# A hybrid decoder layer on one core: reordered VectorE, ScalarE and GpSimd work in the recurrence

**Profiler page.** One profiled execution on the slowest core, in us unless ns is written; L12 is line 12 of the kernel. 1 busy time (PEld: TensorE's weight loads), 2 busy tenths in 40 slices (PEclk: granted clock), 3 DMA queues, 4 the chain that ended last, 5 costly groups with the idle time before them and its releaser, 6 DMA issues. The chain is left out here.

```text
span 1907.9 us, 29776 instructions
## 1 busy us (share of the span) xinstructions
PE 1789.9 (94%) x10212; PEld 1488.6 (78%) x10212; DVE 1394.7 (73%) x2780; ACT 1028.0 (54%) x2223; POOL 562.1 (29%) x865
## 2 busy tenths in 40 slices
PE   5999999999989889878999999999999998999999
PEld 3778888888867767757888888887777776788887
DVE  6955466777758878867455577776799885977987
ACT  3522225777756757743212387777576674343442
POOL 1000026676713324310002377673243331000000
PEclk9999999999999999999999999999999999999999
DMA  9372332222163423546341421223533246368342
GB/s 362 133 243 83 116 113 81 76 71 84 38 225 99 123 89 117 156 156 256 106 155 67 147 66 38 73 82 122 177 116 112 80 153 219 129 236 287 123 171 88
DMA packets 175876, 255.94 MB, mean 134 GB/s; under 512 B 13040, under 2 KB 105584, under 8 KB 168304
## 3 DMA queue, kind: packets, MB, share of 16 engines
q1 hardware_dynamic: 175728, 254.05, 39.8%
HBM read 179.95 MB, written 74.06 MB: 133 GB/s over the span
## 5 line engine op out<-in xcount | busy, mean ns | idle before, releaser
L934 PE MATMUL bank<-ob_hi,oa_hi 128*128 128x512 f32 x448 | 176.7, 395 | 11.7 <-DVE ob_lo L2289 7.5
L934 PE MATMUL bank<-wq_hi,h_hi 128*128 128x384 f32 x512 | 177.7, 347 | 1.7 <-DVE u L2094 1.7
L934 PE MATMUL bank<-ob_lo,oa_hi 128*128 128x512 f32 x448 | 175.6, 392 | 0.0
L934 PE MATMUL bank<-ob_hi,oa_lo 128*128 128x512 f32 x448 | 175.6, 392 | 0.0
L934 PE MATMUL bank<-wq_hi,h_lo 128*128 128x384 f32 x512 | 172.6, 337 | 0.0
L934 PE MATMUL bank<-wq_lo,h_hi 128*128 128x384 f32 x512 | 172.5, 337 | 0.0
L1401 ACT ACTIVATE g_hi<-g_raw 128x2048 fp32r<-128x2048 f32 x35 | 67.0, 1915 | 195.3 <-PE bank L934 167.4
L1573 ACT ACTIVATE sm<-sm,neg_m 128x257 f32<-128x257 f32 x256 | 127.3, 503 | 18.3 <-DVE neg_m L2159 18.3
L2653 POOL TENSOR_TENSOR k_out<-b_cum 128x512 f32<-128x512 f32 x32 | 39.0, 1220 | 307.4 <-DVE b_cum L2124 307.4
L1907 DVE TENSOR_TENSOR g_lo<-g_raw,g_hi 128x2048 fp32r<-128x2048 f32 x35 | 80.7, 2305 | 62.0 <-ACT g_hi L1401 62.0
L2595 POOL TENSOR_TENSOR ang<-pos_f,freq 128x256 f32<-128x256 f32 x2 | 1.2, 617 | 417.3 <-DVE g_lo L1907 417.3
(11 more groups left out here) (284 smaller groups left out, 5379.3 us busy)
## 6 DMA issues: line engine op xcount, KB each, us to landing
g_raw<-in_w_in SPq DMA_DIRECT2D x24, 1024.0 KB, 6.2
o_lower<-mixed_cols SPq DMA_DIRECT2D x32, 512.0 KB, 5.3
rq_raw<-in_w_in SPq DMA_DIRECT2D x56, 256.0 KB, 3.0
nat_rows<-u SPq DMA_DIRECT2D x48, 256.0 KB, 2.5
raw<-in_w_in SPq DMA_DIRECT2D x8, 1536.0 KB, 6.6
o_upper<-in_w_out SPq DMA_DIRECT2D x24, 512.0 KB, 7.7
wa<-in_w_ada SPq DMA_DIRECT2D x8, 1024.0 KB, 11.9
g_q<-gate_cols SPq DMA_DIRECT2D x64, 128.0 KB, 2.6
```

The lines of the kernel that those rows point to most:

```text
L934: mm = pe.matmul(dst, a, b, start=(first and m == 0), stop=(last and m == 2), **more)
```

**Old kernel.**

- median of 3 runs: 1911.31 us (1910.04 to 1911.66)
- profiled execution: 1910.04 us; its span 1907.9 us
- busy: TensorE, VectorE, ScalarE, GpSimd: 94%, 73%, 54%, 29% of the span
- mean granted TensorE clock: 0.985
- DMA: 255.94 MB, 134 GB/s on average

**Reference program.**

```python
h = rms_norm(x, norm_w) * (1 + scale) + shift
f = lower + (1 - lower) * sigmoid(f_in)            # forget gate of the recurrence
k, logf = 1 - f, log(f)
b = cumsum(logf, axis=chunk)
q_dec, k_inv, k_out = q * exp(b), k * exp(-b), k * exp(b_last - b)
a = where(causal, q_dec @ k_inv.T, 0)              # inside a chunk
u = k_out.T @ v                                    # what a chunk adds to the state
S_next = exp(b_last)[..., None] * S + u
o = a @ v + q_dec @ S
y = x + gate * (concat(attention, rms_norm(o) * silu(g)) @ w_out)
```

**Change tried.** The slots of x move one place earlier, and so do the pieces of the gate. The squares of x leave their places in front of the decays: one place is now behind the decays of half b, one at the end of a pass. On VectorE, P2's split goes ahead of the forget gate of half a; the sums T1 and T2 of the weights go to the end of the pass before; the mix of half b of the head before and the SiLU gate go behind the forget gate of half b; the carry of the states of half a goes ahead of the scan of half b; in the last pass the splits for what follows the recurrence change places. GpSimd's roots follow the squares.

```diff
--- before.py
+++ after.py
@@ -399,7 +399,7 @@
 
             return 20 * n + kind[0] + kind[1] * c + 1
 
-        X_SLOTS = [(1, 2)] + [(h, slot) for h in range(2, 7) for slot in range(3)]
+        X_SLOTS = [(1, 1), (1, 2)] + [(h, slot) for h in range(2, 6) for slot in range(3)] + [(6, 0), (6, 1)]
 
         def x_half_at(s, h, slot):
 
@@ -410,18 +410,10 @@
             half = x_half_at(s, h, slot)
             return half // 2 if half is not None and half % 2 == 0 else None
 
-        def x_block_first(s, h):
-
-            return x_block_at(s, h, 1)
-
-        def x_block_second(s, h):
-
-            return x_block_at(s, h, 2) if x_block_at(s, h, 2) is not None else x_block_at(s, h + 1, 0)
-
         def gate_at(s, h, place_):
 
-            piece = 2 * (h - 1) + place_ - 1
-            return piece if s + 1 == SEGS and 0 <= piece < 8 else None
+            piece = 2 * (h - 1) + place_
+            return piece if s + 1 == SEGS and piece < 8 else None
 
         def w_use(s, index):
 
@@ -741,6 +733,7 @@
                     load_x(1)
                 else:
                     sp.dma_start(gate_bc[:], b_gate).then_inc(gate_in, 16)
+                    load_gate(0)
                 for h in range(1, RHEADS):
                     a, b = 2 * h - 1, 2 * h
                     last = h + 1 == RHEADS
@@ -1263,7 +1256,7 @@
                 half = x_half_at(s, h, slot)
                 if half is not None:
                     transpose_half(half)
-                if s + 1 == SEGS and slot == 0 and h in (3, 5):
+                if s + 1 == SEGS and slot == 2 and h in (2, 4):
                     gate_row(h // 2 - 1)
 
             def rec_head(s, h):
@@ -1651,7 +1644,7 @@
 
             def x_squares(s, t):
 
-                at = [2 * h - (3, 2, 1)[slot] for h in range(1, RHEADS) for slot in range(3)
+                at = [2 * h - (2, 2, 1)[slot] for h in range(1, RHEADS) for slot in range(3)
                       if x_block_at(s, h, slot) is not None]
                 return NBLK + 2 * sum(1 for i in at if i <= t) if s + 1 < SEGS else 0
 
@@ -1686,11 +1679,13 @@
                 decays(s, t)
                 rest_decays(s, t)
 
-            def square_next(m, gates):
-
-                if m is not None:
-                    act.wait_ge(rgs_ok, gates)
-                    square_block(m)
+            def square_next(s, h, late):
+
+                for slot in (2,) if late else (0, 1):
+                    m = x_block_at(s, h, slot)
+                    if m is not None:
+                        geq(act, rgs_ok, s * REC_T + 2 * h - (1 if late else 2) + 1)
+                        square_block(m)
 
             def rec_head(s, h):
                 a, b = 2 * h - 1, 2 * h
@@ -1703,7 +1698,6 @@
                 copy_product(s, h, P1)
                 rec_hi(s, h, P6)
                 chain_end(s, a)
-                square_next(x_block_first(s, h), s * REC_T + a)
                 rec_hi(s, h, P5)
                 mix_squares(s, b - 2)
                 gate_tanh(s, a)
@@ -1714,9 +1708,9 @@
                 forget_log(s, b)
                 copy_product(s, h, P5)
                 rec_hi(s, h, P7)
-                square_next(x_block_second(s, h), s * REC_T + b)
                 chain_end(s, b)
                 mix_copy(s, b - 2)
+                square_next(s, h, True)
                 if last and s + 1 < SEGS:
                     weights_hi(GU * (s + 1), 0)
                 if last and s + 1 == SEGS:
@@ -1727,6 +1721,7 @@
                 if not last:
                     rec_hi(s, h + 1, P1)
                     keys_copy(s, b)
+                    square_next(s, h + 1, False)
                 elif s + 1 < SEGS:
                     hi_a11(s + 1)
                     keys_copy(s, b)
@@ -1771,6 +1766,7 @@
                 rec_hi(s, 1, P1)
                 gate_tanh(s, 0)
                 keys_copy(s, 0)
+                square_next(s, 1, False)
                 for h in range(1, RHEADS):
                     rec_head(s, h)
                 if s + 1 < SEGS:
@@ -2424,17 +2420,19 @@
                     dve.scalar_tensor_tensor(r_mix[b][:, q, :], bank[7][:, tokens(q)], o_rinv[:, q:q + 1],
                                              rg_w[b][:, q, :], ALU.mult, ALU.mult).then_inc(rmix_ok, 1)
 
...
@@ -2446,52 +2444,52 @@
             def rec_head(s, h):
                 a, b = 2 * h - 1, 2 * h
                 last = h + 1 == RHEADS
+                rec_lo(s, h, P2)
                 forget_gate(s, a)
                 carry(s, b - 2)
-                rec_lo(s, h, P2)
-                rec_t1_t2(s, h)
                 forget_sums(s, a)
                 rec_lo(s, h, P6)
                 copy_slot(s, h - 1, 2)
+                normalize_next(s, h, False)
                 gate_place(s, h, 0)
                 decay_q(s, a)
                 add_c11(s, h)
                 rec_lo(s, h, P5)
                 rec_t4(s, h)
-                mix(s, b - 2)
-                rec_gate(s, a)
                 scores_copy(s, a)
                 rec_lo(s, h, P3)
                 forget_gate(s, b)
-                normalize_next(x_block_first(s, h))
+                mix(s, b - 2)
                 rec_t3(s, h)
+                rec_gate(s, a)
+                copy_slot(s, h, 0)
+                rec_lo(s, h, P7)
+                carry(s, a)
                 forget_sums(s, b)
-                copy_slot(s, h, 0)
-                carry(s, a)
-                rec_lo(s, h, P7)
                 add_c12(s, h)
                 decay_q(s, b)
                 rec_lo(s, h, P4)
                 copy_slot(s, h, 1)
                 gate_place(s, h, 1)
                 if last and s + 1 < SEGS:
-                    weights_lo(GU * (s + 1), 0)
-                elif last:
-                    out_lo(0, 0, 0)
+                    modulate_a11(s + 1)
                 add_c22(s, h)
-                normalize_next(x_block_second(s, h))
-                if last and s + 1 < SEGS:
-                    modulate_a11(s + 1)
+                normalize_next(s, h, True)
                 mix(s, a)
                 scores_copy(s, b)
                 rec_gate(s, b)
                 if not last:
                     rec_lo(s, h + 1, P1)
+                    rec_t1_t2(s, h + 1)
+                elif s + 1 < SEGS:
+                    weights_lo(GU * (s + 1), 0)
+                    lo_a11(s + 1)
+                else:
+                    out_lo(0, 0, 0)
 
             def rec_into_dense(s):
                 t, n = REC_T - 1, GU * (s + 1)
                 forget_gate(s, t)
-                lo_a11(s + 1)
                 carry(s, t - 1)
                 forget_sums(s, t)
                 decay_q(s, t)
@@ -2525,6 +2523,7 @@
                 if s + 1 == SEGS:
                     dve.memset(g_ones[:], 1.0)
                 rec_lo(s, 1, P1)
+                rec_t1_t2(s, 1)
                 rec_gate(s, 0)
                 scores_copy(s, 0)
                 for h in range(1, RHEADS):
...
```

More of the change, by code:

```diff
@@ L2425, in mix, with normalize_next @@
                                              rg_w[b][:, q, :], ALU.mult, ALU.mult).then_inc(rmix_ok, 1)
-            def normalize_next(m):
-                if m is not None:
-                    normalize_half(m)
+            def normalize_next(s, h, late):
+                for slot in (2,) if late else (0, 1):
+                    m = x_block_at(s, h, slot)
+                    if m is not None:
+                        normalize_half(m)
             def copy_slot(s, h, slot):
@@ L2666, in output_root, with root_next @@
                 inverse_root(o_rinv, o_var, o_ss, RK, orinv_ok, 2 * T)
-            def root_next(m):
-                if m is not None:
-                    root_half(m)
+            def root_next(s, h, late):
+                for slot in (2,) if late else (0, 1):
+                    m = x_block_at(s, h, slot)
+                    if m is not None:
+                        root_half(m)
             def recurrence(s):
@@ L2676, in recurrence @@
                 meet(pool, rec_phase(s))
+                root_next(s, 1, False)
                 for h in range(1, RHEADS):
@@ L2679, in recurrence @@
                     decayed_keys(s, a)
-                    root_next(x_block_first(s, h))
                     output_root(s, b - 2)
                     decayed_keys(s, b)
-                    root_next(x_block_second(s, h))
+                    root_next(s, h, True)
                     output_root(s, a)
+                    if h + 1 < RHEADS:
+                        root_next(s, h + 1, False)
                 decayed_keys(s, REC_T - 1)
```

**Estimate beforehand.** The prediction took TensorE, busy 94% of the span, to bound the kernel. Gains of 21 us less charges of 8 and 2 us made about 11 us net, so 1900 us, 8 times in 10 between 1888 and 1913.

**After the run.** Slower: a run takes 1.1% more time than it did.

The kernel became slower: 1932.61 us median (1930.98 to 1935.39) against 1911.13 us, a ratio of 1.0114 with a 95% interval of 1.0097 to 1.0132.

What follows compares the result with a forecast made beforehand.

Steps and rivals of the forecast that it cites:

- 21 us of gains: TensorE's waits in the two recurrences and the seam: 8 us squares, 8 copy of P5, 2 states, 3 seam.
- 10 us of charges: Costs set against the gains: 8 us for the later scan of half b, 2 us for two loads of x.
- no term for the early places: Recurrences: no charge for earlier slots of x and gate pieces, save 2 us for two loads at a head's end.
- two loads of x: End of a head in the recurrences: loads that now press on the square there, charged 2 us.
- the scan behind the carry: Half b in each of 14 heads: later scan charged 0.6 us each, 8 us, with squares gone from that chain.
- strongest counter-case: Later scan costs each of 14 heads about 1.7 us, 24 us against 21 gained, time 1914 us; slower had chance 0.14.
- The slack that it counted: Half b: GpSimd's last product ended at 659.81 us, TensorE came at 660.73, leaving 0.92 us of slack.
- the squares: Before the chunk products: squares moved behind the decays remove two waits, the longest 4.1 us, gaining about 8 us.
- the copy of P5: ScalarE's copy in the recurrences: forget gate now precedes mix and SiLU gate, gaining 8 of 10.7 us of wait.
- earlier states: Carried states in the recurrences come a little earlier, gaining 2 us; their wait was 5.1 us.
- the seam into the second dense part: After the recurrence: splits moved ahead give about 3 us.

**Why the prediction was wrong.**

The forecast was 1900 us, 11 us faster, from 21 us of gains and 10 us of charges; the kernel took 1932.6 us, 21.5 us more than before. The ledger that the runs give, each figure the difference of two medians in the order in which the parts were added:

| part of the change | measured |
|---|---|
| squares behind the decays (1911.3 to 1899.6) | -11.7 us |
| the rest of VectorE's order, scan still ahead of the carry (to 1893.6) | -6.0 us |
| scan of half b behind the carry (to 1913.0) | +19.4 us |
| pieces of the gate one place earlier (to 1922.0) | +9.1 us |
| slots of x one place earlier (to 1932.6) | +10.6 us |

The second and third figures join runs made beside different runs of the kernel before (1911.3 and 1910.8 us); each taken against its own, they are -5.5 and +18.9 us.

**The main cause.** Three of the change's moves cost 39.1 us together, and its others give 17.7 back. One of the three is the scan of half b behind the carry, told below (19.4 us). The other two move work to the start of a recurrence, where its data are not there yet: the first square waited 12.29 us for x on ScalarE, ahead of the first forget gate, and the first piece of the adaLN gate 6.25 us for its weights on VectorE, ahead of the first decayed query. TensorE stood 13.18 and 8.84 us behind them (none at the first place before, 4.00 at the second). Putting both back gives 19.7 us. That most of this is the queue, and not the work itself, is shown by asking for the data ahead of the four loads of 1 MB that bring sums for the products: 1917.4 us with everything else of the change in place, 15.2 us less, and 1.68 us of wait for x. The other 4.5 us stay with the early places: TensorE still stood 2.57 us behind the square and 4.17 us behind the piece.

The Trainium skill says in "DMA: Bandwidth & Descriptors", in the section on queues, rings and completion order, that on each DMA engine descriptors are consumed in the order of the ring. The trace agrees as far as it shows order: the four sums and x landed in the order of their issue, the sums 4.9, 7.0, 9.2 and 11.3 us after it, and x, issued last, 11.5 us.

**The step that failed first: no term for the early places.** The prediction saw two loads of x that would press on a square at a pass's end (2 us) and took the slots themselves, and the pieces of the gate, as free; they cost 19.7 us. It did not ask of the first slot when its load is issued. The trace of before had the answer: the loads of x were issued there at 556.7 us, behind the four sums, and landed some 12.3 us later, while the new place of the first square comes right after a copy of the keys that ended at about 556.3.

**The step that was mis-sized: the scan behind the carry.** The prediction charged 0.6 us to each of 14 passes, 8 us, and named the full price, 24 us, as its strongest counter-case. It is 19.4 us, or 1.4 us a pass. The slack that it counted, 0.92 us between GpSimd's last product for half b and TensorE's chunk products, was the right thing to look at, and with the scan late TensorE does wait there, 16.0 us in 14 passes. But the traces show a second way in which a late scan hurts. ScalarE comes to the exponentials early and stands in front of them (31.8 us in the first recurrence with the scan behind, 4.5 with it ahead), and all that is behind them in its list, P4's rounding among it, moves with them: that rounding came 3.4 us later in the first pass. And the scan went behind more than the carry, whose 2.64 us the prediction counted: the SiLU gate, P7's split and, in passes with such work, a copy for x stand ahead of it too, and in the first pass it began 4.4 us later. Which of these weighs most was not parted.

**The step that held in part: the squares.** They were to give 8 us, from two waits of about 4 us before the chunk products; moved alone, they give 11.7. The two long waits did go, but the others before the chunk products grew, and their sum fell from 18.1 to 14.2 us only. Another 4.5 us came off TensorE's wait for ScalarE's copy of P5 (10.7 to 6.2), a gain that the prediction had put down to VectorE's order. So that the total was not far off is luck in part. The charge of 2 us for two loads of x was of the right kind: with the squares moved alone ScalarE waited 5.7 us for x at the ends of two passes, and TensorE 1.4 us behind it.

**The rest of the gains.** The forecast had 13 us: 8 from the copy of P5, 2 from earlier states, 3 at the seam into the second dense part. The wait for ScalarE's copy of P5 did go, from 10.7 us to none in the list of the kernel after, but while the scan is behind the carry TensorE waits for VectorE's sum that reads P7 instead (1.8 us before, 7.4 after). The states became no earlier for TensorE: 5.1 us of waits before, 9.4 and 8.8 us after. A gain that the forecast had no term for is the first decayed query of each recurrence: with P2's split and the sums T1 and T2 out of the way of the first scan, TensorE waited 1.5 us for it in place of 4.0, once the slots and the pieces were put back. All of VectorE's order but the scan gave 6.0 us net, and with slots, pieces and scan put back the kernel took 1893.6 us, 17 us less than before.

**What fell on the way.** That the mix and the SiLU gate behind the scores make VectorE's list too long was a plausible reading of 2.15 us of idle time just ahead of the scores. Put back while the scan was behind the carry, they changed the time by 0.6 us, within the noise.

**What stays open.** The 6.0 us were not split into their parts, and TensorE's listed waits do not show them: they sum to 103.2 us with the squares moved alone and to 104.4 with the rest of VectorE's order, while its busy time fell from 1787.0 to 1781.9 us. The scan was put back only with slots and gate put back too; with those in their new places its price may differ. The last pass and the seam were not tried by themselves.

**What to carry to other kernels.**

Before work moves to an earlier place in an engine's list, find when its data are asked for and what is in the queue ahead of them: an early place in front of a chain can be worse than a late one when a load decides, as the first square showed (12.29 us). When an early link of a chain is moved, look at the engine that waits at the next: what is behind that wait in its list moves too, so the price isn't only the delay less the slack at the chain's end. And a change of many small moves is best measured in parts: this one held 17.7 us of gain under 39.1 us of loss.

**What the hardware showed.**

The long waits cost TensorE more than their length. Stretches of the kernel after, behind the wait of 13.18 us (start and end, length, busy us and count of TensorE, weight loads, VectorE, ScalarE, GpSimd, then granted clock, DMA share, GB/s):

```profile
569.30:572.50 3.20, 3.15 (x8) 2.50 (x9) 2.60 (x7) 2.43 (x3) 0.75 (x2) 0.50 0.00 0
...
580.00:584.00 4.00, 4.00 (x20) 3.33 (x19) 1.96 (x3) 2.59 (x11) 1.21 (x3) 1.00 0.08 13
```

The granted clock was 0.50, the lower of its levels (1.2 GHz), and a product of 512 columns took 0.63 us; at the higher level (2.4 GHz, granted 1.00), in the second stretch, it took 0.39. Of two short waits, with the loads asked for ahead, one was followed by the lower clock and one was not. Behind the wait of 2.57 us the first products took 0.39 to 0.47 us, and from 1.5 us on they took 0.63 us as well. Behind a wait of 2.42 us, at 568.18 us in the same trace, they stayed at 0.39 to 0.47 us:

```profile
560.70:563.30 2.60, 2.60 (x8) 2.01 (x7) 2.39 (x8) 0.94 (x2) 0.00 (x0) 0.50 0.96 384
...
568.10:571.00 2.90, 2.82 (x13) 2.38 (x14) 0.00 (x0) 0.00 (x0) 1.70 (x2) 1.00 0.45 136
```
